# Activation halves side by side: one 512-column product per high-weight tile in the expert halves

## What was changed

All 128 u tiles use `tile_wide` in place of `tile_T`. A high-weight block is multiplied once, with the 512 columns of `xh` and `xl` together, into a whole PSUM bank; the low-weight blocks still add 256 columns to its left half. VectorE then adds the two halves of the bank into `us` in SBUF, and ScalarE's gelu reads `us` after that instead of PSUM. VectorE does this sum between its two splits of a tile, behind a wait for the product.

```diff
+            def tile_wide(b, spare=None):
+                reserve(b)
+                o, both = reg(b), ps[:, b, :]
+                for kc0 in range(0, KC, 8):
+                    j = high()
+                    for kc in range(kc0, kc0 + 8):
+                        c = slice(kc % 8 * P, (kc % 8 + 1) * P)
+                        begin(mm(both, wh[:, j, c], x2[:, kc].rearrange("p s t -> p (s t)"), start=kc == 0, stop=False),
+                              kc % 8 == 0)
...
+                    low()
+                    for kc in range(kc0, kc0 + 8):
+                        c = slice(kc % 8 * P, (kc % 8 + 1) * P)
+                        m = mm(o, wl[:, j, c], xh[:, kc, :], start=False, stop=kc == KC - 1)
+                m.then_inc(*k.up(f"full_v{b}"))
...
             for c in range(HALF):
-                tile_T(c % 2, spare=7 if c == 1 else None)
+                tile_wide(c % 2, spare=7 if c == 1 else None)
...
                 for b in range(8):
-                    tile_T(b % 2)
+                    tile_wide(b % 2)
...
+            def summed(b):
+                half()
+                full = k.next(f"full_v{b}")
+                act.wait_ge(*full)
+                half(True)
+                act.wait_ge(S[f"free_v{b}"], full[1])
...
-                done(b)
-                f(ag[:, c, :], ps[:, b, 0:T], ACT.Gelu_apprx_tanh).then_inc(*k.up(f"free_a{b}"))
+                summed(b)
+                f(ag[:, c, :], us[:, b, :], ACT.Gelu_apprx_tanh).then_inc(*k.up("act"))
...
+            def added(b):
+                half()
+                take(b)
+                v.tensor_reduce(us[:, b, :], ps[:, b, :].rearrange("p (s t) -> p t s", s=2), AX.X,
+                                ALU.add).then_inc(*k.up(f"free_v{b}"))
+                half()
...
             for c in range(ROUTE_ROW):
-                split()
+                added(c % 2)
...
             for c in range(ROUTE_ROW, HALF):
...
-                split()
+                added(c % 2)
                 for n in (2 * i, 2 * i + 1):
                     weigh(n, c)
                     if n + 2 < 64:
                         one_hots(n + 2)
...
+                    take(b)
+                    v.tensor_reduce(us[:, b, :], ps[:, b, :].rearrange("p (s t) -> p t s", s=2), AX.X,
+                                    ALU.add).then_inc(*k.up(f"free_v{b}"))
```

More of the change, by code:

```diff
@@ L183 @@
     "PE v0": {"begun": 8, "got xkl_ready": 4},
-    "PE u1": {"full_a0": 4, "begun": 16, "full_a1": 4},
+    "PE u1": {"full_v0": 4, "begun": 16, "full_v1": 4},
     "PE v1": {"begun": 8, "got xkl_ready": 4},
@@ L191 @@
     "ACT v0": {"hi": 8, "got land0": 1, "got land1": 1, "got land2": 1, "got land3": 1, "xkh_ready": 4},
[1 row of a table removed]
+    "ACT u1": {"hi": 16, "got land0": 2, "got land1": 2, "got land2": 2, "got land3": 2, "act": 8, "got full_v1": 4, "got full_v0": 4, "gate_ready": 8, "got gate_free": 8},
     "ACT v1": {"hi": 8, "got land0": 1, "got land1": 1, "got land2": 1, "got land3": 1, "xkh_ready": 4},
@@ L199 @@
     "DVE v0": {"lo": 8, "got land0": 1, "got land1": 1, "got land2": 1, "got land3": 1, "xkl_ready": 4, "got xkh_ready": 4},
-    "DVE u1": {"lo": 32, "got land0": 4, "got land1": 4, "got land2": 4, "got land3": 4, "got gate_ready": 16, "gate_free": 16, "gbuf_free": 2, "got g1_in0": 1, "got g1_in1": 1},
+    "DVE u1": {"free_v0": 8, "free_v1": 8, "lo": 32, "got land0": 4, "got land1": 4, "got land2": 4, "got land3": 4, "got gate_ready": 16, "gate_free": 16, "gbuf_free": 2, "got g1_in0": 1, "got g1_in1": 1},
     "DVE v1": {"lo": 8, "got land0": 1, "got land1": 1, "got land2": 1, "got land3": 1, "xkl_ready": 4, "got xkh_ready": 4},
@@ L352, in build @@
         stage = at("stage", 74, [P, 2, HALF, 16])
+        us = nd_causal
         gt_row = nc.alloc_sbuf_tensor_at("gt_row", [P, 2, T], F32, offset=xk0)
@@ L532, in tile_T @@
                 fresh.clear()
+            def tile_wide(b, spare=None):
[7 more added lines that the diff above has]
+                              kc % 8 == 0)
+                    if spare is not None and kc0 == 8:
+                        reserve(spare)
+                        wide(j, spare)
+                    low()
[3 more added lines that the diff above has]
+                m.then_inc(*k.up(f"full_v{b}"))
             def tile_pair(banks, readers):
@@ L1104, in _ @@
                 keys_of(h - 1)
+            marks["u0"] = k.n["full_v0"], k.n["full_v1"]
             for c in range(HALF):
-                tile_T(c % 2, spare=7 if c == 1 else None)
+                tile_wide(c % 2, spare=7 if c == 1 else None)
                 if c == 0:
@@ L1121, in _ @@
             residual("v0", HALF)
+            marks["u1"] = k.n["full_v0"], k.n["full_v1"]
             for b in range(8):
-                tile_T(b % 2, spare=None if b else 7)
+                tile_wide(b % 2, spare=None if b else 7)
             with k.loop("u1", pe, 7):
                 for b in range(8):
-                    tile_T(b % 2)
+                    tile_wide(b % 2)
             residual("v1", HALF)
@@ L1734, in stage_out, with full_from @@
                     flag("g1_staged")
+            def full_from(counts):
+                for b in range(2):
+                    k.n[f"got full_v{b}"] = counts[b]
+            def summed(b):
[4 more added lines that the diff above has]
+                act.wait_ge(S[f"free_v{b}"], full[1])
+            full_from(marks["u0"])
             for c in range(ROUTE_ROW):
                 b = c % 2
-                done(b)
-                f(ag[:, c, :], ps[:, b, 0:T], ACT.Gelu_apprx_tanh).then_inc(*k.up(f"free_a{b}"))
+                summed(b)
+                f(ag[:, c, :], us[:, b, :], ACT.Gelu_apprx_tanh).then_inc(*k.up("act"))
                 if c == 0:
@@ L1750, in _ @@
                 t = 8 * (i + 1)
-                done(b)
+                summed(b)
                 act.wait_ge(*k.next("gate_free"))
-                f(gt_row[:, b, 0:t], ps[:, b, 0:t], ACT.Gelu_apprx_tanh).then_inc(*k.up("act" if t < T else f"free_a{b}"))
+                f(gt_row[:, b, 0:t], us[:, b, 0:t], ACT.Gelu_apprx_tanh).then_inc(*k.up("act"))
                 if t < T:
-                    f(ag[:, c, t:T], ps[:, b, t:T], ACT.Gelu_apprx_tanh).then_inc(*k.up(f"free_a{b}"))
+                    f(ag[:, c, t:T], us[:, b, t:T], ACT.Gelu_apprx_tanh).then_inc(*k.up("act"))
                 flag("gate_ready")
@@ L1772, in gated_rows @@
                         early_rows(ag)
-                    done(b)
+                    summed(b)
                     act.wait_ge(*k.next("gate_free"))
-                    f(gt3[:, b, :], ps[:, b, 0:T], ACT.Gelu_apprx_tanh).then_inc(*k.up(f"free_a{b}"))
+                    f(gt3[:, b, :], us[:, b, :], ACT.Gelu_apprx_tanh).then_inc(*k.up("act"))
                     flag("gate_ready")
+            full_from(marks["u1"])
             with k.loop("u1", act, 7):
```

## The computation

```python
def chunk(args):
    xb, eb, gb = args
    a = jax.nn.gelu(jnp.einsum('nd,ned->ne', xb, u_tab[eb]))
    return jnp.einsum('ne,ned->nd', a * gb, v_tab[eb])
```

## The kernel as it stood

| what | before |
|---|---|
| time, median of 3 runs | 3983.04 us (3982.28 to 3984.31) |
| span of the profiled execution | 3974.8 us |
| busy over the span: PE, DVE, ACT | 99%, 61%, 50% |
| searches in u0, 2590 to 2610 us: busy PE, DVE, ACT | 20.00, 19.21, 9.17 us |
| route stage, 2740 to 2860 us: busy PE, DVE, ACT | 120.00, 95.22, 93.33 us |
| u1, 3400 to 3500 us: busy PE, DVE, ACT | 100.00, 51.65, 47.52 us |
| TensorE's granted clock in all of these stretches | 1.00 (2.4 GHz) |

### One profiled run, no edit

The page is one execution under the profiler, slowest core; times in us unless marked ns, Lnnn a source line. Parts: engine busy times, 40 slices in busy tenths (PEclk is TensorE's granted clock), DMA queues, the critical chain, the costliest instruction groups (busy, mean ns, idle before and its releaser), DMA issues.

```text
span 3974.8 us, 82642 instructions
## 1 busy us (share of the span) xinstructions
PE 3931.7 (99%) x33899; PEld 3890.2 (98%) x33899; DVE 2423.6 (61%) x3562; ACT 2005.7 (50%) x3047; POOL 69.8 (2%) x74
## 2 busy tenths in 40 slices
PE   8999999999999999999999999999999999999998
PEld 8999999999999999999999999999999999999998
DVE  7655565575555556555666667987755555555555
ACT  7555554454444444455554554457754444444443
POOL 2000000000000000000000000000000000000000
PEclk9999999999999999999999999999999999999999
DMA  5545555555555555444335544555555556665553
GB/s 212 181 164 177 177 174 193 197 184 193 196 191 190 192 196 189 170 167 149 130 128 191 180 170 152 189 191 178 184 201 190 191 195 217 211 213 190 196 193 127
DMA packets 111189, 726.09 MB, mean 183 GB/s; under 512 B 11296, under 2 KB 11424, under 8 KB 29184
## 3 DMA queue, kind: packets, MB, share of 16 engines
q1 hardware_dynamic: 105904, 701.55, 51.4%
q0 software_dynamic: 5072, 21.50, 1.7%
HBM read 712.52 MB, written 10.49 MB: 182 GB/s over the span
## 4 chain that ended last, share of the span: by engine, by line
PE 89%; DVE 6%; ACT 3%; issue 1%; DMA 0%; DVEq 0%; SPq 0%; ACTq 0%
PE ps L522 17%; PE ps L530 17%; PE ps L523 17%; PE ps L611 9%; PE ps L618 9%; PE ps L613 9%; DVE wl L1814 3%; ACT oh_g L1721 1%; ACT wh L1157 1%; PE ps L578 1%; PE ps L583 1%; PE ps L684 1%; PE ps L579 1%; DVE oh_g L2665 1%; PE ps L703 1%
## 5 line engine op out<-in xcount | busy, mean ns | idle before, releaser
L1814 DVE TENSOR_TENSOR wl<-raw,wh 128x1024 fp32r<-128x1024 f32 x1328 | 1622.9, 1230 | 1361.2 <-ACT wh L1157 1355.2
L1157 ACT ACTIVATE wh<-raw 128x1024 fp32r<-128x1024 f32 x1328 | 1402.4, 1060 | 1772.0 <-PE ps L611 599.1
L522 PE MATMUL ps<-x,wh 128*128 128x256 f32 x6560 | 1554.5, 279 | 1.6 <-ACT qt L1249 1.0
L523 PE MATMUL ps<-x,wh 128*128 128x256 f32 x6560 | 1540.5, 277 | 0.0
L522 PEld LDWEIGHTS ps<-x,wh 128*128 128x128 f32 x6560 | 1233.9, 188 | 8.8 <-issue 6.1
L523 PEld LDWEIGHTS ps<-x,wh 128*128 128x128 f32 x6560 | 1233.9, 188 | 0.5
L530 PE MATMUL ps<-x,wl 128*128 128x256 f32 x6560 | 884.0, 277 | 0.3 <-DVE wl L1814 0.3
L530 PEld LDWEIGHTS ps<-x,wl 128*128 128x128 f32 x6560 | 810.7, 188 | 0.5 <-DVE wl L1814 0.5
L611 PE MATMUL ps<-xkh,wh 128*128 128x256 f32 x3328 | 776.2, 276 | 3.1 <-DVE xkl L1825 1.9
L613 PE MATMUL ps<-xkl,wh 128*128 128x256 f32 x3328 | 775.4, 276 | 0.0
L611 PEld LDWEIGHTS ps<-xkh,wh 128*128 128x128 f32 x3328 | 624.8, 188 | 4.7 <-DVE xkl L1825 2.9
(11 more groups left out here) (396 smaller groups left out, 2457.8 us busy)
## 6 DMA issues: line engine op xcount, KB each, us to landing
raw<-in_w_in SPq DMA_DIRECT2D x184, 1024.0 KB, 4.8
raw<-in_expert_u SPq DMA_DIRECT2D x128, 1024.0 KB, 4.8
raw<-in_expert_v SPq DMA_DIRECT2D x128, 1024.0 KB, 4.8
raw<-in_w_ffn_gate SPq DMA_DIRECT2D x44, 1024.0 KB, 4.7
raw<-in_w_ffn_up SPq DMA_DIRECT2D x44, 1024.0 KB, 4.8
raw<-in_w_ffn_down SPq DMA_DIRECT2D x44, 1024.0 KB, 4.7
raw<-in_w_out SPq DMA_DIRECT2D x32, 1024.0 KB, 4.8
raw<-in_w_branch SPq DMA_DIRECT2D x16, 1024.0 KB, 5.0
```

The costliest lines, as they stand in the source:

```text
L522: begin(mm(o, wh[:, j, c], x_h[:, kc, :], start=kc == 0, stop=False), kc % 8 == 0)
L523: mm(o, wh[:, j, c], x_l[:, kc, :], start=False, stop=False)
L1157: f(wh[:, u % 4, 0:width], raw[:, ring, c:c + width], ACT.Copy).then_inc(*k.up("hi"))
L1814: v.tensor_tensor(wl[:, u % 4, 0:width], raw[:, ring, c:c + width], wh[:, u % 4, 0:width].bitcast(F32), ALU.subtract).then_inc(*k.up("lo"))
```

## A guess before measuring

TensorE was taken as busy 99% of the span, but in u0 not alone at the limit, with a VectorE-ScalarE loop in the route stage. 3983 + 20 + 5 - 3 = 4005 us; predicted 4004, 3989 to 4020 for 8 in 10.

## Timing with the edit

New time over old: 1.0101, so slower.

The kernel after takes 4022.99 us (median of 4 runs, 4021.91 to 4023.73) against 3983.56 us before (4 runs): 39.4 us more, a ratio of 1.0101 with a 95% interval of 1.0089 to 1.0112. It was forecast as slower, 4004 us with 3989 to 4020 as the range: right in its direction, too low in its size.

What follows compares the result with a forecast made beforehand.

Steps and rivals of the forecast that it cites:

- +20 us for the route stage: Route stage of u0: the sum lengthens the VectorE-ScalarE loop by 0.62 us for each of 32 tiles, +20 us.
- +5 for the searches: Searches in u0: 28 sums are 17 us more VectorE work, of which perhaps 12 is absorbed, +5 us.
- -3 for u1: u1: joining pairs saves between nothing and 7 us, taken as 3 us; the sum costs nothing as VectorE is half idle.
- the lead: Searches: TensorE's two tiles of lead, with VectorE's idle time, were to take perhaps 12 of 17 us.
- The rival: u0 and u1: wide product saves 0.0138 us a pair, loop grows only 3 us: 3965 us; faster by over 0.2%: 0.11.

## Review

### Why the prediction was wrong in its size

The main cause of the 39.4 us is the sum that VectorE makes of the two halves of each bank, in the first 64 tiles (u0), where it makes VectorE, alone or in a loop with ScalarE, slower than TensorE: with the sum left out and the wide products kept, the kernel took 3994.7 us, 28.3 us less than the 4023.0 us after the change. The other part is the wide product itself, one of 512 columns in place of two of 256: with two products of 256 columns in its place and the sum kept, it took 4015.6 us, 7.4 us less. Together that is 35.7 us; of the rest, 3.3 us is what the wide products cost in the first 32 tiles when the sum is gone, and what the sum hides when it is there.

The forecast had +20 us for the route stage, +5 for the searches and -3 for u1, 22 us in all. Measured in the traces, these grew by 17.4, 14.9 and 5.5 us (nearer 7), and the seams between them by 3.9. So most of what was missed lies in the searches, 10 us, and in the sign of u1, some 9 us.

**The route stage, the last 32 tiles of u0, forecast +20 us, measured +17.4: right in its mechanism.** The argument was that the sum stands between VectorE's two splits, on a closed loop with ScalarE that never waits for TensorE, so that the loop grows by the whole of it. The round, from ScalarE's splits of one tile to those of the next, went from 7.32 to 7.92 us and the stage grew by 17.4 us from its first gelu to its last, 31 rounds apart. "Never" was a little too strong: in 9 rounds before, ScalarE did wait for TensorE, 1.9 us in all. Moved ahead of the splits, into the time in which VectorE waits for ScalarE, the same sum left the round at 7.32 us and the kernel at 4003.7 us, 19.2 us less. TensorE had been busy for 120.00 of 120 us there before, which hid that a loop of the two other engines was just as long. The Trainium skill, page "Perfetto Trace Analysis", section "Identifying the Most-Contended Engine", says that the busy share of matmuls is not a good measure of distance to the roofline, because they are pipelined; by that rule the 120.00 us say little. The traces here agree: in this stage before, 14 products of 256 columns take 2765.60 - 2763.95 = 1.65 us from start to start, 0.118 us each, where in u1 they take 0.113 us, and the busy share reads full in both.

```profile
2763.95 0.28 PE L522 MATMUL ps<-x,wh 128*128 128x256 f32 x1
...
2765.60 1.10 PE L530 MATMUL ps<-x,wl 128*128 128x256 f32 x8
```

**The searches, the first 32 tiles of u0, forecast +5 us, measured +15: a term of the right kind, sized too small.** 28 sums were taken as 17 us of VectorE's work, rightly (25 of them took 17.1 us in the trace, and one holds VectorE for 0.60 us from its start to the next instruction's). The step that failed was that VectorE's idle time and the two tiles by which TensorE may run ahead would take 12 us of it. They took some 2. The first 32 tiles took 183.9 us instead of 169.0. VectorE had been busy for 19.21 of 20 us before. The idle time ahead of its splits shrank by only 2.4 us in 150 us (3.7 to 1.3). And the lead was already spent, because TensorE needs a flag that VectorE sets behind its last search: before the change that flag came 0.28 us ahead of the transposes that need it, and after it 15.0 us later, counted from the first product of the stage. As an estimate, the 29 sums ahead of the searches' end are 29 x 0.60 = 17.4 us, and less the 2.4 us of idle time these are the 15.0. The lead can't be bought either: with a third bank, which gives TensorE one more tile of lead, the wait for the bank vanished, the one for the end of the searches grew from 1.6 to 4.1 us, and the kernel took 4025.8 us. Products of 256 columns left the stage at 183.7 us, so TensorE's work isn't what bounds it. Without the sum it took 172.3 us; the 3.3 us over before are the wide products' own.

**u1, the last 64 u tiles, forecast -3 us, measured +5.5 to 7: wrong in sign.** This is the second step that failed. The argument was that a product costs either the same per column or has something fixed that joining two of them saves. The runs show a third case: the wide product costs more per column. Eight of them start in 1.87 us, 0.234 us each, where a pair of 256 takes 0.227 us; at 64 tiles of 16 that is 1024 x 0.007 = 7 us. u1 took 349.3 us with wide products and no sum, and 341.2 us with the sum and two products of 256 (342.5 before), so the products account for it and the sum for none. The estimate rested on the recorded durations of 256 and 384 columns, which say how long one product is under way and not how closely the next follows. The Trainium skill, page "TensorE: Matmul & The Clock Gate", section "Back-to-back issue gap", gives an isolated gap of N / 2.4 + 2.5 ns at the full clock, 216 ns for 512 columns; by it, as an estimate, the change would win 2.5 ns a pair. The trace disagrees for these float32r products, with 234 ns for one and 227 ns for two, and the measurement decides. Why 512 columns run slower isn't settled: no run separates the width of the product from the whole bank that it writes.

**The seams between the stages had no term** and grew by 3.9 us in the traces. Behind the route stage TensorE waits 2.6 us for VectorE's `xkl` after the change, where it waited 0.4 us before, and then runs at a granted clock of 0.54 to 0.60 between 2946 and 2950 us, where the clock stayed at 1.00 before. With the sum left out it still waits 2.0 us, so the sum isn't what makes this wait; what does isn't settled.

**The rival, that the loop has slack and the wide product saves 14 ns a pair (3965 us): refuted in both halves**, by the 7.92 us round and the 0.234 us product.

### What to carry to other kernels

Before work is moved from a busy engine to one that looks half free, look at each stage's round rather than at the average: VectorE was busy for 61% of the span, and had almost no time left in the one stage (19.21 of 20 us busy) and only one free place of 1.4 us per round in another. If a round is a loop between two helpers, put new work where one of them waits for the other; the same 0.6 us, 32 times, cost 19 us between two splits and nothing in front of them. If one engine's flag holds another, look how early it comes: here it came 0.28 us ahead, so nearly all that was added to VectorE's searches was lost. And price a wider instruction by the distance between starts, not by its recorded duration: here the joined product cost 7 ns more than the two.

### What the runs showed of the hardware that was not expected

- A float32r product of 512 columns follows the last after 0.234 us in u1, slower than two of 256 (0.227 us), with the granted clock at 1.00 and no waits.
- The distance between two float32r products of 256 columns isn't one number at a granted clock of 1.00: 0.113 us in u1 and 0.118 us in the route stage of the kernel before. Why isn't settled.
- Short stretches of half clock (1.2 GHz) come and go in a kernel whose TensorE hardly rests, also ahead of the change. Between 1820 and 1830 us, where both kernels run the same code, the first row is of before and the second of after:

```profile
1820.00:1830.00 10.00, 10.00 (x89) 9.81 (x88) 2.74 (x4) 5.61 (x8) 0.00 (x0) 1.00 0.31 105
```

```profile
1820.00:1830.00 10.00, 10.00 (x61) 9.81 (x61) 1.92 (x3) 4.55 (x7) 0.00 (x0) 0.67 0.32 105
...
1825.00:1826.00 1.00, 1.00 (x6) 1.00 (x6) 0.00 (x0) 0.05 (x1) 0.00 (x0) 0.50 0.86 352
```

  TensorE had been busy without a break before the clock fell (10.00 of 10 us between 1810 and 1820, 89 products, as in the kernel before). From 1800 to 1860 us the kernel after holds 485 products against 512, 27 fewer, some 3 us. Nine other runs of the kernel before fall in two groups: four between 3977.1 and 3979.8 us with a mean clock of 0.999, five between 3983.9 and 3985.0 us with 0.997 or 0.998. Such stretches may be the difference, but those runs have no trace that would show it.
- The clock also falls behind a wait: with three banks it was 0.50 from 2680 to 2686 us, right after TensorE had stood still for 4.11 us. After the change, with two banks, TensorE stood still for 1.62 us at the same place and the clock stayed at 1.00.
